# Layer 1 attention: both maps' scores in the two row halves of TensorE, the distance penalty from ScalarE's bias, one exponential over two banks

**Profile.** How to read it: one execution, slowest core, us unless ns; L and a number is a source line. 1 busy time by engine, 2 the same in 40 slices (tenths; PEclk the granted TensorE clock), 3 DMA queues, 4 the chain that set the end, 5 groups by cost and what they waited for, 6 DMA issues and landing times.

```text
span 3982.4 us, 83660 instructions; the slowest of 8 cores (3971.4 to 3982.4 us)
## 1 busy us (share of the span) xinstructions
PE 3881.6 (97%) x29693; PEld 2181.3 (55%) x29693; DVE 1653.5 (42%) x3204; ACT 2175.0 (55%) x4016; POOL 237.5 (6%) x455
## 2 busy tenths in 40 slices
PE   6999999999999999999999999999999999999998
PEld 2565444447767675444446554444576776644445
DVE  4444423235443545325344443232455435552313
ACT  4999312127878886214259973121388897941211
POOL 0000001010000000010000001000100000001100
PEclk9999999999999999999999999999999999999999
DMA  4200444441110011547441015444310101036643
GB/s 111 36 15 18 70 69 83 74 65 18 19 18 11 11 23 28 119 82 156 75 99 48 15 23 88 67 87 67 55 19 10 18 10 21 13 61 102 127 76 72
DMA packets 67407, 217.05 MB, mean 55 GB/s; under 512 B 9184, under 2 KB 11744, under 8 KB 64320
## 3 DMA queue, kind: packets, MB, share of 16 engines
q0 software_dynamic: 57136, 171.31, 26.4%
q1 hardware_dynamic: 9584, 38.30, 2.8%
q10 hardware_dynamic: 288, 2.10, 0.2%
HBM read 364.86 MB, written 16.78 MB: 96 GB/s over the span
## 4 chain that ended last, share of the span: by engine, by line
PE 91%; DVE 3%; ACT 2%; issue 2%; DMA 1%; DVEq 0%; ACTq 0%; POOLq 0%
PE ps L1218 30%; PE ps L1233 13%; PE ps L1334 7%; PE ps L1181 6%; PE ps L1266 5%; PE ps L1310 3%; PE ps L1193 3%; PE ps L1308 3%; PE ps L1365 3%; PE ps L1165 3%; PE ps L1284 3%; PE ps L1347 2%; PE ps L1250 2%; PE ps L1045 1%; PE ps L1113 1%
## 5 line engine op out<-in xcount | busy, mean ns | idle before, releaser
L1218 PE MATMUL ps<-sb 128*128 128x512 bf16 x5632 | 1230.2, 380 | 8.8 <-DMA sb<-wflat 8.8
L1558 ACT ACTIVATE sb<-ps 128x512 bf16<-128x512 f32 x1760 | 947.2, 604 | 169.8 <-PE ps L1310 58.3
L1218 PEld LDWEIGHTS ps<-sb 128*128 128x128 bf16 x5632 | 551.2, 98 | 674.2 <-issue 15.0
L1526 ACT ACTIVATE sb<-ps 128x512 f32<-128x512 f32 x352 | 209.5, 597 | 861.4 <-PE ps L1218 861.1
L1334 PE MATMUL ps<-sb 128*128 128x129 bf16 x5280 | 587.7, 219 | 0.0
L1515 ACT ACTIVATE sb<-ps 128x512 bf16<-128x512 f32 x1024 | 537.5, 611 | 31.9 <-PE ps L1181 25.5
L1334 PEld LDWEIGHTS ps<-sb 128*128 128x128 bf16 x5280 | 435.7, 97 | 209.7 <-issue 0.2
L1747 DVE TENSOR_TENSOR sb<-sb,ps 128x512 f32<-128x512 f32 (+1 forms) x456 | 308.8, 678 | 557.0 <-PE ps L1233 300.7
L1789 DVE TENSOR_TENSOR sb<-sb,ps 128x512 bf16<-128x512 f32 x352 | 241.8, 687 | 705.1 <-PE ps L1218 668.2
L1233 PE MATMUL ps<-sb 128*128 128x512 bf16 x2464 | 533.0, 379 | 0.0
L1455 ACT ACTIVATE sb<-sb 128x512 bf16<-128x512 f32 (+3 forms) x328 | 197.0, 616 | 548.3 <-DVE sb L1747 543.1
(11 more groups left out here) (109 smaller groups left out, 3566.1 us busy)
## 6 DMA issues: line engine op xcount, KB each, us to landing
sb<-wflat POOLq DMA_DIRECT2D x214, 512.0 KB, 5.5
sb<-wflat POOLq DMA_DIRECT2D x133, 352.0 KB, 5.2
sb<-xT SPq DMA_DIRECT2D x18, 1024.0 KB, 8.8
outT<-sb SPq DMA_DIRECT2D x28, 512.0 KB, 6.6
sb<-wflat POOLq DMA_DIRECT2D x16, 256.0 KB, 5.4
sb<-wflat POOLq DMA_DIRECT2D x8, 384.0 KB, 5.9
sb<-xT ACTq DMA_DIRECT2D x2, 1024.0 KB, 12.7
outT<-sb SPq DMA_DIRECT2D x8, 256.0 KB, 2.5
```

Of the source, the lines that this page charges most:

```text
L1218: ins = pe.e.matmul(k.PS(b), w[:, which * 1024 + kc * 128: which * 1024 + (kc + 1) * 128], k.HNap(kc, c * 512, (c + 1) * 512), start=kc == ...
L1558: act.e.activation(out=k.pt1[:, (t % 6) * 512:(t % 6 + 1) * 512], in_=k.PS(k.banks.of[key]), func=AF.Exp, scale=1.0).then_inc(k.p_ready.h, ...
```

**Starting point.**

- time, median of 3 runs: 3981.67 us
- profiled execution, its own time: 3984.0 us
- its span: 3982.4 us (cores: 3971.4 to 3982.4)
- granted TensorE clock, mean of a core: 0.995 to 0.997
- TensorE busy: 3881.6 us, 97%
- ScalarE busy: 2175.0 us, 55%
- VectorE busy: 1653.5 us, 42%
- chain that ended last: TensorE 91%, VectorE 3%, ScalarE 2%, issue 2%

**Task.**

```python
def diff_attention(q, k, v, lam, slopes):
    ...
        dist = jnp.abs(qpos[:, None] - kpos[None, :]).astype(jnp.float32)
        bias = -slopes[:, None, None] * dist[None]
        s = jnp.einsum('bqhmd,bkhmd->mbhqk', qblk, k).astype(jnp.float32) * scale + bias[None, None]
        p = jax.nn.softmax(s, axis=-1)
        a = (p[0] - lam * p[1]).astype(v.dtype)
        return jnp.einsum('bhqk,bkhe->bqhe', a, v)
```

**Patch.**

- The keys and queries of both maps lie in one tile, map 0 in partitions 0 to 63, map 1 in 64 to 127, without extra rows. A pair of score matmuls, one in each row half of the array (`tile_position=(64 * m, 0)`), writes two neighbouring banks.
- One exponential goes over both banks, 1024 elements. Its bias, one value per key and block, carries the key's part of the penalty, relative to a reference query. The query's part is a factor, applied when the accumulators are read.
- That factor differs by the side of the diagonal, so the key blocks are summed in two sides (j below 4c + 2, and from there on). VectorE multiplies the first side's sums into SBUF (`lsb`) and adds the second side's to them. The three banks of accumulators `acc0`, `acc1` and `accC` are all read at every end of a side.
- On diagonal blocks a matmul per map adds -2 * slope * (overshoot) for the queries on the other side of the key.
- Scores have two slots of two banks; the projections have one bank instead of two; the values' product follows two pairs behind. Up to three projection pieces are put ahead of the first product of a side. ScalarE and VectorE copy queries and keys in one instruction for both maps. The constants' loads for the extra rows are gone.
- The squares for the norm ahead of layer 1's feed-forward part start while the attention of the last head still runs.

```diff
+    def abias():
+        t = np.zeros((128, 8, 28), np.float32)
+        for h in range(8):
+            slope = 2.0 ** (-(h + 1))
+            for i in range(14):
+                t[:, h, i] = slope * (128.0 * (i - 12) + p_ - REF_LEFT)
+                t[:, h, 14 + i] = -slope * (128.0 * (i + 2) + p_ - REF_RIGHT)
+        return t.reshape(128, 224)
...
+    def afac():
+        t = np.zeros((128, 8, 8), np.float64)
+        for h in range(8):
+            slope = 2.0 ** (-(h + 1))
+            for qb in range(4):
+                t[:, h, qb] = np.exp(-slope * (128.0 * qb + p_ - REF_LEFT))
+                t[:, h, 4 + qb] = np.exp(slope * (128.0 * qb + p_ - REF_RIGHT))
+        return t.reshape(128, 64).astype(np.float32)
...
+    add("sident", 1024, lambda: (-2.0 * slopes8[None, :, None] * np.eye(128)[:, None, :]).reshape(128, 1024).astype(np.float32))
+    b_ = np.arange(256, dtype=np.float64)
+    add("past", 512, lambda: np.concatenate([np.maximum(128.0 + p_[:, None] - b_[None, :], 0.0),
+                                             np.maximum(b_[None, :] - p_[:, None], 0.0)], axis=1).astype(np.float32))
...
+    def take2(self, group, key, emptied):
+
+        b, former = self.take(group, key, emptied)
+        second = self.holder.get(b + 1)
+        self.holder[b + 1] = (emptied, key)
+        self.written[b + 1] = self.written[b]
+        return b, former, second
...
+            for side in range(2):
+                own = [j for j in js if (j >= 4 * c + 2) == (side == 1)]
+                out += [(h, c, j, side, i, len(own)) for i, j in enumerate(own)]
...
+        if t >= LAG1:
+            u = t - LAG1
+            hh, cc, j, side, i, n = pairs[u]
+            if i == 0 and u > 0:
+                for k in range(3):
+                    if queue and (k == 0 or queue[0][0] != "o1"):
+                        credit -= projection()
+                    elif outs and k == 0:
+                        piece()
+                        co.sided = True
             co.put("pv1", s, u)
...
-        co.sided = False
+            if i == n - 1:
+                ended(hh, cc, side)
         co.pump()
         credit += spread
...
-         "attn1": {"s": [0, 1, 2], "acc0": [3], "acc1": [4], "accC": [5], "side": [6, 7]},
-         "attn1_last": {"s": [0, 1, 2], "acc0": [3], "acc1": [4], "accC": [5], "side": [6], "n": [7]},
+         "attn1": {"s": [0, 2], "acc0": [4], "acc1": [5], "accC": [6], "side": [7]},
+         "attn1_last": {"s": [0, 2], "acc0": [4], "acc1": [5], "accC": [6], "side": [7], "n": [7]},
...
 def pe_s1(pe, k, s, t):
-    h, c, j, m, i, n = k.t1[t]
+    h, c, j, side, i, n = k.t1[t]
     bs = h % 2
     key = (s, "p1", t)
-    b = bank(pe, k, "s", key, k.p_ready)
-    pe.wait_ge(k.kext_in[bs], (s, h))
-    pe.wait_ge(k.qext_in, s)
-    pe.wait_ge(k.dve_out, (s, "kready", h, j // 4))
+    b, former, second = k.banks.take2("s", key, k.p_ready)
+    for x in (former, second):
+        if x is not None:
+            pe.wait_ge(*x)
+    pe.wait_ge(k.dve_out, (s, "qk1", h, j // 4))
     pe.wait_ge(k.act_out, (s, "qk0", h, c))
     r = j - 4 * c
...
+    own = 0 <= r < 4
+    for m in range(2):
+        rows = slice(64 * m, 64 * m + 64)
+        ins = pe.e.matmul(k.PS(b + m), k.ka[bs][rows, j * 128:(j + 1) * 128], k.qa[bs][rows, c * 512:(c + 1) * 512],
+                          start=True, stop=not own, skip_group_check=True, tile_position=(64 * m, 0))
+    if own:
+        lo, hi = ((0, 128), (0, 256), (256, 512), (384, 512))[r]
+        src = (128, 0, 256, 256)[r]
+        pe.wait_ge(k.past_in[0], s)
+        pe.wait_ge(k.past_in[1], s)
+        for m in range(2):
+            ins = pe.e.matmul(k.PS(b + m, lo, hi), k.sid[:, h * 128:(h + 1) * 128], k.past[:, src:src + hi - lo],
+                              start=False, stop=True, skip_group_check=True)
     ins.then_inc(k.scores_full.h, k.scores_full.mark(key))
     if t + 1 == len(k.t1) or k.t1[t + 1][0] != h:
         k.scores_full.also((s, "lasttile", h))
...
 def pe_pv1(pe, k, s, t):
...
+    h, c, j, side, i, n = k.t1[t]
+    keys = [(s, "acc", h, c, side, m) for m in range(2)] + [(s, "accC", h, c, side)]
+    v = k.vh[h % 2][:, j * 129:(j + 1) * 129]
+    pa = k.pt1[:, (t % 6) * 1024:(t % 6 + 1) * 1024]
     pe.wait_ge(k.p_ready, (s, "p1", t))
     pe.wait_ge(k.act_out, (s, "v1", h, j // 4))
...
+    for m in range(2):
+        ab = bank(pe, k, "acc%d" % m, keys[m], k.dve_out) if i == 0 else k.banks.of[keys[m]]
+        for qb in range(3):
+            pe.e.matmul(k.PS(ab, qb * 129, (qb + 1) * 129), pa[:, m * 512 + qb * 128: m * 512 + (qb + 1) * 128], v,
+                        start=i == 0 and qb == 0, stop=i == n - 1, skip_group_check=True)
+    cb = bank(pe, k, "accC", keys[2], k.dve_out) if i == 0 else k.banks.of[keys[2]]
+    for m in range(2):
+        ins = pe.e.matmul(k.PS(cb, m * 129, (m + 1) * 129), pa[:, m * 512 + 384:(m + 1) * 512], v,
+                          start=i == 0 and m == 0, stop=i == n - 1, skip_group_check=True)
+    ins.then_inc(k.pv_done.h, k.pv_done.mark((s, "p1", t)))
     if i == n - 1:
-        k.pv_done.also((s, "end", h, c, m))
+        k.pv_done.also((s, "end", h, c, side))
...
-    act.e.activation(out=k.qa[bs][0][0:64, cols], in_=k.PS(b, 0, 512, 0, 64), func=AF.Copy, scale=0.125)
-    act.e.activation(out=k.qa[bs][1][0:64, cols], in_=k.PS(b, 0, 512, 64, 128), func=AF.Copy, scale=0.125).then_inc(
+    act.e.activation(out=k.qa[bs][:, cols], in_=k.PS(k.banks.of[key]), func=AF.Copy, scale=0.125).then_inc(
...
 def act_s1(act, k, s, t):
+    h, c, j, side, i, n = k.t1[t]
     key = (s, "p1", t)
     if t >= 6:
         act.wait_ge(k.pv_done, (s, "p1", t - 6))
     act.wait_ge(k.scores_full, key)
...
+    b = k.banks.of[key]
+    col = h * 28 + j - 4 * c + 12
+    act.e.activation(out=k.pt1[:, (t % 6) * 1024:(t % 6 + 1) * 1024], in_=k.ps[:, b * 512:(b + 2) * 512], func=AF.Exp,
+                     bias=k.cst("abias")[:, col:col + 1], scale=1.0).then_inc(k.p_ready.h, k.p_ready.mark(key))
 
 
...
-    for m in range(2):
...
+    dve.e.tensor_copy(out=k.ka[h % 2][:, c * 512:(c + 1) * 512], in_=k.PS(k.banks.of[key])).then_inc(
+        k.dve_out.h, k.dve_out.mark(key))
...
+def dve_end1(dve, k, s, h, c, side):
+
+    keys = [(s, "acc", h, c, side, m) for m in range(2)] + [(s, "accC", h, c, side)]
+    f = k.cst("afac")[:, h * 8 + 4 * side: h * 8 + 4 * side + 4]
+    lsb = k.lsb[c % 2]
+    last = lsb.rearrange("p (m x) -> p m x", m=2)[:, :, 387:516]
+    dve.wait_ge(k.pv_done, (s, "end", h, c, side))
+    if side == 0:
+        if c >= 2 or h > 0:
+            dve.wait_ge(k.dve_mid, (s, "o", h, c - 2) if c >= 2 else (s, "o", h - 1, c + 2))
+        for m in range(2):
+            a3 = k.PS(k.banks.of[keys[m]], 0, 387).rearrange("p (a b) -> p a b", b=129)
+            l3 = lsb[:, m * 516: m * 516 + 387].rearrange("p (a b) -> p a b", b=129)
+            dve.e.tensor_tensor(out=l3, in0=a3, in1=f[:, 0:3].unsqueeze(2).to_broadcast([128, 3, 129]), op=ALU.mult).then_inc(
+                k.dve_out.h, k.dve_out.mark(keys[m]))
+        c3 = k.PS(k.banks.of[keys[2]], 0, 258).rearrange("p (a b) -> p a b", b=129)
+        dve.e.tensor_scalar(last, c3, f[:, 3:4], None, ALU.mult).then_inc(k.dve_out.h, k.dve_out.mark(keys[2]))
+        return
+    dve.wait_ge(k.dve_out, (s, "accC", h, c, 0))
+    for m in range(2):
+        ab = k.banks.of[keys[m]]
+        for qb in range(3):
+            lq = lsb[:, m * 516 + qb * 129: m * 516 + (qb + 1) * 129]
+            ins = dve.e.scalar_tensor_tensor(out=lq, in0=k.PS(ab, qb * 129, (qb + 1) * 129), scalar=f[:, qb:qb + 1], in1=lq,
+                                             op0=ALU.mult, op1=ALU.add)
+        ins.then_inc(k.dve_out.h, k.dve_out.mark(keys[m]))
+    c3 = k.PS(k.banks.of[keys[2]], 0, 258).rearrange("p (a b) -> p a b", b=129)
+    dve.e.scalar_tensor_tensor(out=last, in0=c3, scalar=f[:, 3:4], in1=last, op0=ALU.mult, op1=ALU.add).then_inc(
+        k.dve_out.h, k.dve_out.mark(keys[2]))
     sm = k.sms[c % 2]
...
+    dve.wait_ge(k.dve_out, keys[2])
+    dve.e.reciprocal(sm[:, 0:8], lsb.rearrange("p (a b) -> p a b", b=129)[:, :, 128]).then_inc(
+        k.dve_mid.h, k.dve_mid.mark((s, "rec1", h, c)))
+    dve.wait_ge(k.dve_mid, (s, "rec1", h, c))
+    dve.e.tensor_scalar(sm[:, 4:8], sm[:, 4:8], k.neglam[:, 0:1], None, ALU.mult).then_inc(
+        k.dve_mid.h, k.dve_mid.mark((s, "lam1", h, c)))
```

More of the change, by code:

```diff
@@ L29, in _tile_kc @@
     return np.ascontiguousarray(sub.transpose(1, 0, 2)).reshape(128, -1)
+REF_LEFT = 128.0
+REF_RIGHT = 384.0
 GROUPS1 = ((0, 1, 2), (3, 4, 5), (6, 7))
@@ L660, in course_last, with pairs1 @@
         co.pump()
-def tiles1():
+def pairs1():
     out = []
@@ L679, in unit1, with course_after_add, square, total @@
     return q + kk + v
+def course_after_add(co, s, name, c, n):
+    def square():
+        if co.clock < co.squared + 1300:
+            co.later(co.squared + 1300 - co.clock, square)
+            return
+        co.squared = co.clock
```

(144 more changed lines are left out.)

92 lines of the change are left out of this document (16 added, 76 removed).

**After the run.** Run time went up by 7.5%.

The changed kernel is slower: the ratio to the kernel before is 1.0749, with a 95% interval of 1.0718 to 1.078. Its profiled execution took 4280.08 us, against 3984.0 us before. (The chip disturbed some executions of most kernels here, so the median of all, 4388.32 us, is higher; ratios and profiles are of undisturbed ones.)

What follows compares the result with a forecast made beforehand. TensorE was taken to bound layer 1's attention. The terms 190 - 20 - 60 - 15 = 95 us gained, plus a few where the norm's squares start earlier, gave 3880 us, range 3815 to 3990.

Steps and rivals of the forecast that it cites:

- a gain of 190 us by the halves: Layer 1's attention, TensorE: row halves running side by side remove 0.216 us for each of 880 pairs, 190 us.
- its term for waits: At 128 ends of sides VectorE empties three banks before the next product; projection pieces cover most, 10 to 20 us stay.
- the price of a change of shape: TensorE changes between whole array and halves twice a pair: 0.04 to 0.1 us a pair, 35 to 90 us added.
- The other outcome that the prediction kept open: Score pairs: halves don't overlap, or shape changes expose weight loads and drains; waits at sides' ends stay: about 4030 us.
- 0.95 us a pair: ScalarE's exponentials, one start for two banks: 836 us for 880 pairs against 915 us.
- hold the last head: ScalarE doesn't bind in heads with projections but holds the last head, clipping perhaps 20 us of the 190.

**Why the prediction was wrong.**

Forecast were 3880 us, from a gain of 190 us by the halves and small costs, with a chance of 0.12 for slower by over 2%; the measured ratio was 1.0749, about 297 us slower.

**The main cause: the projections wait for their one PSUM bank.** Two slots of two banks for the scores and three accumulators leave the projections one bank where they had two. Each group of projection matmuls then has to wait until ScalarE or VectorE has emptied the group before it. TensorE's gaps above 0.2 us ahead of these pieces rose from 16 to 262 us. With the second bank given back, in a kernel that leaves out one of the three accumulator banks for it, the time fell by 193 us, from 4280 to 4087 us; with the second bank taken from the kernel before, and its transposes held back while a projection fills the one left, it rose by 151 us, from 3981 to 4132.5 us (one execution). The step of the prediction that failed here is its term for waits, 10 to 20 us: it spoke of VectorE emptying the accumulators alone, and the projections' bank stood nowhere in it. Waits and half clock in the attention stages rose by 321 us.

**The halves run side by side, but changing the array's shape costs what they save.** The forecast of 0.216 us saved for each of 880 pairs was right: the second matmul starts 3 ns after the first, and TensorE has columns worth 187 us less than with both matmuls over the whole array. The second step that failed is the price of a change of shape, put at 0.04 to 0.1 us a pair, 60 us in its sum; the trace shows 0.099 us on the way in and 0.106 us on the way back, 0.20 us a pair, about 180 us for 880. With both matmuls over the whole array, and all else as changed, the kernel took 16 us more; with two projection banks, the same edit cost 8 us. So this part of the change is worth almost nothing, because each pair stands alone between matmuls of the whole array. The other outcome that the prediction kept open, about 4030 us, let each pair give back all that it saves and more; that was close to this price, but the bank is missing there too. The Trainium skill, "TensorEngine Tiling (Array Packing)", section "Tiling Modes", says under "Key Properties": "Changing tiling mode (not just tile) drains the TensorE". The trace agrees so far as the weight load that follows a change starts 0.1 us late each way; how much of that is the drain, and how much the weight load that then no longer hides, was not separated.

**Reading the accumulators twice cost up to another 79 us.** The key blocks of a query block are now summed in two parts, one for each side of the diagonal, and the accumulators are read at the end of both. For each query block of each head VectorE needs ten instructions for that, three multiplications at the end of the first side and seven additions at the end of the second, of which six in a row take 1.65 us. Whatever else VectorE empties stands behind them: in one case the copy of projected keys that TensorE had finished by 1203.2 us started only at 1205.12 us, and TensorE stood idle for it for 2.5 us. With two projection banks and the accumulators read once, by three instructions, the kernel took 4008 us instead of 4087; the projection pieces ahead of first products were then also put in half as many places, so the 79 us belong to both together. The prediction saw that VectorE must empty three banks, and priced TensorE's wait for these banks (10 to 20 us); the wait for other results behind the same queue it left out. Little of the wait was at the accumulators: 18 us of gaps before value products, in both sequences together, which is what the term of 10 to 20 us had priced.

**One exponential over two banks saved ScalarE nothing.** Forecast were 0.95 us a pair. Back to back, the exponentials of two banks start 1.01 us apart, where two of 512 elements had taken 2 x 0.49 us; all of them together keep ScalarE busy for 952.3 us, 947.2 before. Their row shows a second operand from SBUF, the bias. The Trainium skill, "ScalarE: Activation LUTs", section "What ACT_TABLE_LOAD costs", says that a bias or scale taken from a [128,1] operand adds about 93 ns to an ACTIVATE, and that back-to-back ones overlap by about 93 ns. The trace agrees on the overlap, 0.10 us (1.11 us for one alone, 1.01 us from start to start); what the operand adds no run here shows by itself. It cost little here, since ScalarE waited for 439.6 us ahead of its exponentials, mostly for TensorE. Nor did ScalarE hold the last head, as the prediction had it: there it was busy for 77.75 of 104 us.

**The clock.** In the last head the granted clock was 0.94 where it had been 1.00, with stretches at its lower level (1.2 of 2.4 GHz), and TensorE was busy for 74% of the time. Over both stages the excess in such stretches is 53 us; it is 37 us with two projection banks, and 14 us with the accumulators read once as well. So it went down with the waits inside the changed kernel, but not by them alone: the kernel before with one projection bank had 190 us of waits and only 8 us of this excess. What brings it is not shown.

What stays open: the last head takes 94 us instead of 81 us even with two banks elsewhere and the accumulators read once. A second bank in the last head, with the accumulators still read twice, made it 8.5 us shorter in each sequence and the kernel 12 us faster. ScalarE's and VectorE's work for the next norm, which the change moved there, is the candidate (in the changed kernel VectorE is busy for 62.74 us of the last head, 48.93 before), and was not tried alone. And 16 us of the loss lie outside the attention stages.

**What to carry to other kernels.**

Before a change takes a PSUM bank from anybody, ask who used it, how long its emptying takes and what stands ahead of that in the emptying engine's queue: here one bank out of eight cost 151 us in one kernel and 193 us in the other. A change of array shape has a price each way (0.1 us here): one pair between full matmuls gave back 0.20 us of the 0.216 us saved. By these figures pairs in row halves would pay where several follow each other, which no run here tried. And more instructions on an engine that is only 41% busy still cost, if others wait in its queue: look at what stands ahead of each evacuation, not at the engine's share.

**What the runs showed of the hardware.**

- Matmuls over 64 rows in the two halves of the array run at the same time, into two banks: starts 3 ns apart, 0.39 us for both where one takes 0.38 us.
- From whole array to halves costs 0.099 us, and back 0.106 us, at full clock; with the whole array throughout, the same distances show 0.003 us.
- An exponential of 1024 elements with its bias from SBUF takes 1.115 us, and 1.01 us from one start to the next in a row; one of 512 elements without takes 0.604 us and 0.49 us.
